# Latent attention by head, with values stationary in two column tiles and the head norm done over partitions

### What is the reference?

```python
# S = 512 tokens, 8 heads, value dimension 64, query/key dimension 96, query blocks of 128
def attend(args):
    qn, qr, blk = args
    s = jnp.einsum('bqhd,bkhd->bhqk', qn, k_nope) + jnp.einsum('bqhr,bkr->bhqk', qr, k_rope)
    q_idx = blk * Q_BLOCK + jnp.arange(Q_BLOCK)
    s = jnp.where(key_idx[None, :] <= q_idx[:, None], s.astype(jnp.float32) * scale, -jnp.inf)
    p = jax.nn.softmax(s, axis=-1).astype(v.dtype)
    return jnp.einsum('bhqk,bkhd->bqhd', p, v)

def _head_norm(h):
    return (hf * lax.rsqrt(jnp.mean(hf * hf, -1, keepdims=True) + RMS_EPS)).astype(h.dtype)

# a = attention output, h = mLSTM output
mix = jnp.concatenate([_head_norm(a).reshape(B, S, 512), h.reshape(B, S, 512)], -1) * out_g[l]
x = _layer_norm(DN_ALPHA * x + mix @ w_out[l], ln1_g[l], ln1_b[l])
y = _moe(x, ...)                                   # 64 experts, top 2
x = _layer_norm(DN_ALPHA * x + y, ln2_g[l], ln2_b[l])
```

### What does the change do?

The units go head by head: the four query tiles of head 0 (128, 256, 384 and 512 keys wide), then those of head 1, and so on. The transposed probabilities of a whole head are kept, in four buffers used in turn. After each pair of heads the values of the two heads are the stationary operands, 64 columns each in a column tile of its own, and the transposed probabilities are streamed over them. The result stands in PSUM as (head, value dimension) by token, which is the layout that the output projection reads, so the transposes of the normed tile are gone. ScalarE squares it, one matmul with a block matrix of 1/64 makes the mean squares over partitions, and eight-instruction groups (four matmuls against the identity) add the epsilon times the squared row sum, so that no division by the row sum is needed. ScalarE takes logarithm and exponential for the root, and VectorE scales PSUM by it and by the output gain into the operand of the projection. The output projection of token tile 0 now accumulates both its halves with the attention's last 128 features at the end.

```diff
-    for u in range(TT * H + 6):
+    for u in range(UNITS):                       # UNITS = TT * H + 7
...
-        if u >= 15 and (u - 15) % H == 0:
-            out.append((("mx", (u - 15) // H), "A"))
+        if u >= 12 and (u - 12) % 8 == 0:
+            out.append((("ot", (u - 12) // 8), "N"))
+        if u >= 14 and (u - 14) % 8 == 0:
+            out.append((("ms", (u - 14) // 8), "A"))
...
-                def mix_transposed(t):
-                    b = room(("mx", t))
-                    pe.wait_ge(mix_ready.sem, mix_ready.at(t + 1))
-                    for k in range(4):
-                        last = nc.tensor.transpose(b[:, k * P:(k + 1) * P], mix[t % 2][:, k * P:(k + 1) * P], ident)
+                def values(p):
+                    room(("ot", p))
+                    for i in range(2):
+                        pe.wait_ge(*empty(JOB[("pt", 8 * p + 4 * i + 3)]))
+                    for s in range(TT):
+                        for i in range(2):
+                            h = 2 * p + i
+                            last = nc.tensor.matmul(PB[VD * i:VD * (i + 1), NB + p % 2, s * P:S], mv[:, s, VD * h:VD * (h + 1)],
+                                                    PTh[h % 4][:, s:TT, s * P:(s + 1) * P], start=s == 0, stop=s == TT - 1,
+                                                    tile_position=(0, VD * i), skip_group_check=True)
                     done(last)
+                def mean_squares(p):
+                    b = room(("ms", p))
+                    pe.wait_ge(o_sq.sem, o_sq.at(p + 1))
+                    pe.wait_ge(o_eps.sem, o_eps.at(p + 1))
+                    nc.tensor.matmul(b, C("mean64"), osq[:, :], start=True, stop=False, skip_group_check=True)
+                    for t in range(TT):
+                        last = nc.tensor.matmul(b[:, t * P:(t + 1) * P], seps[:, t * P:(t + 1) * P], ident, start=False, stop=t == TT - 1,
+                                                skip_group_check=True)
+                    done(last)
...
-                    if 4 <= u < TT * H + 4:
-                        t, h = divmod(u - 4, H)
-                        if h == 0 and t >= 2:
-                            pe.wait_ge(o_read.sem, o_read.at(t - 1))
-                        pe.wait_ge(*empty(JOB[("pt", u - 4)]))
-                        for s in range(t + 1):
-                            last = nc.tensor.matmul(PB[:, 6 + t % 2, VD * h:VD * (h + 1)], PT[(u - 4) % 3][:, s * P:(s + 1) * P],
-                                                    mv[:, s, VD * h:VD * (h + 1)], start=s == 0, stop=s == t)
...
-                    if u >= 15 and (u - 15) % H == 0:
-                        mix_transposed((u - 15) // H)
+                    if u >= 12 and (u - 12) % 8 == 0:
+                        values((u - 12) // 8)
+                    if u >= 14 and (u - 14) % 8 == 0:
+                        mean_squares((u - 14) // 8)
...
+                    if t == 0:
+                        pe.wait_ge(*empty(JOB[("ot", 2)]))
+                        bs = [room(("out", t, h)) for h in range(2)]
+                        for h in range(2):
+                            for k in (4, 5, 6, 7, 0, 1, 2):
+                                nc.tensor.matmul(bs[h], XT[:, k, t * P:(t + 1) * P], w[h][:, k, :], start=k == 4, stop=False)
+                        pe.wait_ge(*empty(JOB[("ot", 3)]))
+                        for h in range(2):
+                            done(nc.tensor.matmul(bs[h], XT[:, 3, t * P:(t + 1) * P], w[h][:, 3, :], start=False, stop=True))
+                        return
...
+                def squares(p):
+                    act.wait_ge(*full(("ot", p)))
+                    nc.scalar.activation(osq[:, :], PB[:, NB + p % 2, :], ACT.Square).then_inc(*o_sq.up())
+                def root(p):
+                    b = take(("ms", p))
+                    if p:
+                        act.wait_ge(*empty(JOB[("ot", p - 1)]))
+                    nc.scalar.activation(o_scale, b, ACT.Ln, bias=biases[:, 3:4]).then_inc(*emptying(("ms", p)))
+                    act.wait_ge(*empty(JOB[("ms", p)]))
+                    nc.scalar.activation(o_scale, o_scale, ACT.Exp, scale=-0.5).then_inc(*o_rs.up())
...
+                    if u >= 13 and (u - 13) % 8 == 0:
+                        squares((u - 13) // 8)
+                    if u >= 14 and (u - 14) % 8 == 0:
+                        root((u - 14) // 8)
...
+                def eps_rows(p):
+                    dve.wait_ge(*empty(JOB[("s", 8 * p + 7)]))
+                    if p:
+                        dve.wait_ge(*full(("ms", p - 1)))
+                    for i in range(2):
+                        sums = ssum[:, 8 * p + 4 * i:8 * p + 4 * i + 4].unsqueeze(2).to_broadcast((P, TT, VD))
+                        last = V.scalar_tensor_tensor(seps.rearrange("p (t h e) -> p t h e", t=TT, h=2)[:, :, i, :], sums, RMS_EPS, sums,
+                                                      ALU.mult, ALU.mult)
+                    last.then_inc(*o_eps.up())
+                def head_norm(p):
+                    dve.wait_ge(o_rs.sem, o_rs.at(p + 1))
+                    V.scalar_tensor_tensor(XT[:, p, :], PB[:, NB + p % 2, :], vecT[:, p, 5:6], o_scale, ALU.mult, ALU.mult) \
+                        .then_inc(*emptying(("ot", p)))
...
+                    if u >= 12 and (u - 12) % 8 == 0:
+                        eps_rows((u - 12) // 8)
+                    if u >= 15 and (u - 15) % 8 == 0:
+                        head_norm((u - 15) // 8)
```

More of the change, by code:

```diff
@@ L61, in constants @@
     put("ones", np.ones((1, P)))
+    put("mean64", (i[:, None] // VD == i[None, :] // VD) / float(VD))
     put("future", np.concatenate([np.zeros((P, S - P)), np.where(i[None, :] > i[:, None], -BIG, 0.0)], 1))
@@ L76 @@
 CONST, CAT = constants()
-DVE_STEPS, ACT_STEPS = 174, 53
+DVE_STEPS, ACT_STEPS = 162, 49
+UNITS = TT * H + 7
 def jobs():
@@ L139, in banks @@
             b = NB + name[2]
+        elif name[0] == "ot":
+            b = NB + name[1] % 2
         elif name == "logit":
@@ L234, in hybrid_kernel @@
         Pm = [R4[:, 2048 + S * i:2048 + S * (i + 1)] for i in range(3)]
-        PT = [R4[:, 3584:3584 + S], krT[:, :], ckvT[:, :]]
+        PTh = [r.rearrange("p (t n) -> p t n", t=TT) for r in (R2[:, 0:4 * S], R2[:, 4 * S:8 * S], R4[:, 0:4 * S], R3[:, 0:4 * S])]
         smx = sb("smx", [P, TT * H])
         ssum = sb("ssum", [P, TT * H])
-        mnorm = sb("mnorm", [P, 4, H])
-        mix = [h[:, :, :].rearrange("p t e -> p (t e)") for h in hm]
+        osq, o_scale, seps = hsq, R3[:, 4 * S:5 * S], R3[:, 7 * S:8 * S]
         rtmp = R3[:, 7 * S:8 * S].rearrange("p (i n) -> p i n", i=4)
@@ L307, in hybrid_kernel @@
             "wr_in", "w_a", "w_qkvb", "w_v", "w_o", "out_stored", "arrived", "layer_open", "waited")}
-        n_of = {e: sum(1 for _, x in JOBS if x == e) for e in "AD"}
+        n_of = {e: sum(1 for _, x in JOBS if x == e) for e in "ADN"}
         bank_full = sig("bank_full", len(JOBS))
-        emptied = {"A": sig("emptied_by_act", n_of["A"]), "D": sig("emptied_by_dve", n_of["D"])}
+        emptied = {"A": sig("emptied_by_act", n_of["A"]), "D": sig("emptied_by_dve", n_of["D"]), "N": sig("heads_normed", n_of["N"])}
         def bank(name):
@@ L363, in hybrid_kernel @@
         p_ready = sig("p_ready", TT * H)
-        o_full = sig("o_full", TT)
-        o_read = sig("o_read", TT)
-        o_sq = sig("o_sumsq", TT)
+        o_sq = sig("o_squares", TT)
+        o_eps = sig("o_eps", TT)
         o_rs = sig("o_rstd", TT)
-        mix_ready = sig("mix_ready", TT)
         ln_var = sig("ln_var", 2 * TT)
@@ L504, in _ @@
                 sp.wait_ge(*full(("s", TT * H - 1)))
+                expert(main, 1, l, 1)
+                sp.wait_ge(*full(("ot", TT - 1)))
                 sp.dma_start(ln_gb[0][0], A["ln1_g"][bass.ds(l, 1)].to_broadcast((P, D))).then_inc(ln_in, 16)
                 sp.dma_start(ln_gb[0][1], A["ln1_b"][bass.ds(l, 1)].to_broadcast((P, D))).then_inc(ln_in, 16)
-                expert(main, 1, l, 1)
-                sp.wait_ge(*full(("mx", TT - 1)))
+                sp.wait_ge(*empty(JOB[("ot", TT - 1)]))
                 for i, name in enumerate(("w_gate", "w_up")):
@@ L820, in _ @@
                 pe.wait_ge(kr_copied.sem, kr_copied.at(2))
-                def mix_transposed(t):
-                    b = room(("mx", t))
-                    pe.wait_ge(mix_ready.sem, mix_ready.at(t + 1))
-                    for k in range(4):
-                        last = nc.tensor.transpose(b[:, k * P:(k + 1) * P], mix[t % 2][:, k * P:(k + 1) * P], ident)
-                    done(last)
-                for u in range(TT * H + 6):
+                def values(p):
[8 more added lines that the diff above has]
+                                                    tile_position=(0, VD * i), skip_group_check=True)
+                    done(last)
+                def mean_squares(p):
[7 more added lines that the diff above has]
+                    done(last)
```

(78 more changed lines are left out.)

2 lines of the change are left out of this document (removed).

### What does the profiler show before the change?

How to read it: one execution, slowest core, us unless ns; L and a number is a source line. 1 busy time by engine, 2 the same in 40 slices (tenths; PEclk the granted TensorE clock), 3 DMA queues, 4 the chain that set the end, 5 groups by cost and what they waited for, 6 DMA issues and landing times.

```text
span 1785.0 us, 39894 instructions
## 1 busy us (share of the span) xinstructions
PE 1527.7 (86%) x16232; PEld 970.4 (54%) x16232; DVE 868.7 (49%) x2221; ACT 361.2 (20%) x808; POOL 80.4 (5%) x66
## 2 busy tenths in 40 slices
PE   7999899769988888887599989985998887889883
PEld 4745575455564646464374457554565555465461
DVE  2143664456454545455415266446455554455545
ACT  1332442311111111111223244241110111111112
POOL 0000000400000000000200000030000000000002
PEclk9999989879999999999799997997999999999997
DMA  6204004349999999998220210423999999999991
GB/s 240 93 1 155 10 1 166 142 181 415 419 416 420 416 419 417 419 417 328 91 95 1 90 75 1 165 120 126 418 417 418 417 418 417 419 417 419 370 376 47
DMA packets 98563, 463.69 MB, mean 260 GB/s; under 512 B 12080, under 2 KB 14132, under 8 KB 64192
## 3 DMA queue, kind: packets, MB, share of 16 engines
q1 hardware_dynamic: 98496, 462.79, 64.3%
HBM read 460.67 MB, written 2.10 MB: 259 GB/s over the span
## 4 chain that ended last, share of the span: by engine, by line
PE 49%; DMA 32%; DVE 8%; SPq 4%; issue 3%; ACT 2%; POOL 1%; DVEq 0%; ACTq 0%
DMA ring<-in_w_down 32%; PE PB L683 9%; PE PB L632 8%; PE PB L698 6%; PE PB L864 6%; SPq L451 4%; PE PB L642 3%; PE PB L590 3%; PE PB L832 2%; PE PB L610 2%; PE PB L847 2%; PE PB L797 1%; PE PB L839 1%; PE PB L754 1%; PE PB L784 1%
## 5 line engine op out<-in xcount | busy, mean ns | idle before, releaser
L610 PE MATMUL PB<-ring,XT 128*32 128x128 f32 x8576 | 265.1, 280 | 51.6 <-DMA ring<-in_w_up 44.6
L1254 DVE TENSOR_TENSOR X<-X,PB 128x512 f32<-128x512 f32 x272 | 186.9, 687 | 249.0 <-PE PB L642 249.0
L610 PEld LDWEIGHTS PB<-ring,XT 128*32 128x32 f32 x8576 | 236.4, 112 | 90.4 <-DMA ring<-in_w_up 50.0
L642 PE MATMUL PB<-XT,R 128*128 128x512 f32 x544 | 261.8, 619 | 0.0
L590 PE MATMUL PB<-R 128*128 128x128 bf16 x3264 | 196.9, 224 | 35.8 <-issue 17.5
L590 PEld LDWEIGHTS PB<-R 128*128 128x128 bf16 x3264 | 191.4, 101 | 45.1 <-issue 45.1
L642 PEld LDWEIGHTS PB<-XT,R 128*128 128x128 f32 x544 | 83.6, 188 | 179.8 <-DVE X L1254 133.7
L632 PE MATMUL PB<-ring,R 128*32 128x512 f32 x1072 | 135.7, 638 | 51.5 <-DMA ring<-in_w_down 49.3
L683 PE MATMUL PB<-ring,XT 128*128 128x260 f32 (+2 forms) x512 | 158.1, 471 | 0.7 <-DVE vecT L1274 0.6
L937 ACT ACTIVATE R<-PB 128x64 f32<-128x64 f32 x136 | 30.5, 224 | 503.2 <-PE PB L610 503.2
L683 PEld LDWEIGHTS PB<-ring,XT 128*128 128x128 f32 x512 | 97.9, 192 | 60.0 <-issue 52.0
(11 more groups left out here) (233 smaller groups left out, 1475.7 us busy)
## 6 DMA issues: line engine op xcount, KB each, us to landing
ring<-in_w_gate SPq DMA_DIRECT2D x132, 1024.0 KB, 18.9
ring<-in_w_up SPq DMA_DIRECT2D x132, 1024.0 KB, 20.4
ring<-in_w_down SPq DMA_DIRECT2D x132, 1024.0 KB, 20.0
ring<-in_w_in SPq DMA_DIRECT2D x6, 2048.0 KB, 8.5
ring<-in_w_out SPq DMA_DIRECT2D x4, 2048.0 KB, 10.5
ring<-in_w_in SPq DMA_DIRECT2D x2, 2080.0 KB, 13.9
ring<-in_w_in SPq DMA_DIRECT2D x2, 1664.0 KB, 8.6
X<-in_x SPq DMA_DIRECT2D x4, 512.0 KB, 6.8
```

Source lines behind the costliest of these rows:

```text
L610: last = nc.tensor.matmul(PB[32 * j:32 * j + 32, 2 + q % 2, 0:P], xgT[:, k * P + CAP * q:k * P + CAP * (q + 1)], w[:, :, k, :, j, :], star ...
L642: nc.tensor.matmul(PB[:, 6 + half, :], WT[:, t * P:(t + 1) * P], ysb[:, 512 * half:512 * (half + 1)], start=True, stop=True).then_inc(path ...
L1254: V.tensor_tensor(a, a, PB[:, 6 + half, :], ALU.add).then_inc(path.added[half], 1)
```

### How fast was the old version?

| | |
|---|---|
| measured times, us | 1791.77 median of 3 (1789.79 to 1793.73) |
| the profiled execution's own time, us | 1787.31 |
| its span, us | 1785.0 |
| TensorE matmul busy | 1527.7 us, 86% |
| VectorE busy | 868.7 us, 49% |
| ScalarE busy | 361.2 us, 20% |
| the chain that ended last | PE 49%, DMA 32%, DVE 8% |
| attention units, first layer | 216.8 to 276.28 us, 59.5 us |
| attention units, second layer | about 1072 to 1131.3 us, 59.3 us |

### Did it help?

Run time went down by 0.7%.

The kernel after takes 1777.87 us (median of 6, 1776.76 to 1780.47) against 1790.78 us for the kernel before beside it (median of 6): ratio 0.993, 95% interval 0.9915 to 0.9945, so 12.9 us or 0.7% faster.

A forecast was written before the change was run, and what follows sets the result against it. TensorE's own work was taken to bound the attention units. Some 3 us saved a layer, against 3 to 3.5 us of new waits, with the clock loss unchanged, gave a forecast of 1790.5 us, range 1780 to 1800.

The forecast's parts named there:

- What bounds the stretch: Attention units: TensorE busy 56.8 of 59.5 us a layer, so its own work bounds them; savings count once per layer.
- What the instructions cost: TensorE in the units, per layer at full clock: removed and added instructions priced, saving some 3 us before new waits.
- Two column tiles: Streamed values, 64 instructions over 2 x 10240 columns: overlapping tiles should halve 17.2 us to about 9 to 10.
- The mean squares: Added TensorE work per layer: 8 passes of 0.43 us and 32 short instructions of 0.118, 7.2 us.
- The waits behind the last pair: Before the output projection: about 1.5 us bare, another 0.5 for the last copies; the rest hides behind 12 us of projection.
- The net of it all: Units, per layer: some 3 us saved by TensorE, taken back by new waits of 3 to 3.5 us.
- The lower clock left in on both sides: Units, 219.7 to 239.9 us: about 20 us at the lower clock, costing some 10 us, assumed unchanged by the change.

### Why was the prediction wrong?

**The main cause.** The gain is TensorE's clock. Measured from the first scores to the output projection, the kernel before lost 10.1 and 10.5 us in its two layers at 1.2 GHz, and the kernel after 0.0 and 3.2 us. The work of the same stretch grew, from 49.4 and 47.9 us to 51.0 and 50.5 us. The two together make -13.2 us, against -12.9 us measured. Over whole executions the mean time lost to the clock fell from 112.3 to 95.6 us, while the rest rose from 1676.3 to 1680.8 us.

**What bounds the stretch: right.** It was said that TensorE's own work bounds the attention units and that a microsecond there counts once a layer. The units became 8.4 and 4.7 us shorter, 13.1 us together, and the kernel 12.9 us.

**What the instructions cost: near, with two terms off.** Two column tiles were reckoned to overlap, for 9 to 10 us a layer; the values took 2.30 us a pair, 9.3 us with the last pair's 2.38. The Trainium skill, on the page "TensorE: Matmul & The Clock Gate", Part 3 under "The mechanism", has matmuls in different tiles of the array overlap. The trace agrees: 2560 columns in two passes, one tile after the other, would take 4.3 us at 0.43 us for 512 columns, and they took 2.30. The mean squares were put at 7.2 us a layer and measured 8.0 (1.10 + 0.89 us a pair). The waits behind the last pair were put at 2 us a layer and measured 2.75 (1.14 + 0.88 + 0.73 us). The net of it all was put at nothing; the work in fact rose by 1.6 and 2.6 us a layer.

**The lower clock left in on both sides: this step failed.** The prediction read the 20 us at 1.2 GHz as following from a sparse stretch ahead of the scores that the change leaves as it is, and so left a loss of 10 us a layer in on both sides. The sparse stretch is where the clock falls: with its gaps filled by useless matmuls it no longer fell there. But how long it then stays down is no fixed cost; it depends on what comes next. With the eight 128-key units of the first query tile next, the kernel before stayed down for 20.5 us in both layers. With 384-key units next it was back after 6.9 and 3.5 us, and with the same narrow units' scores widened to 512 useless columns there was no early low stretch in the first layer and one of 6.9 us in the second. The kernel after, whose units alternate between 128 and 512 keys, had none in the first layer and 6.9 us in the second.

**Why the old order drops again.** In each of these three altered kernels with the old order the clock also fell later in the units, in both layers, and the row of narrow units is not what made it fall. With the gaps filled, the narrow units ran at 2.4 GHz; the clock fell at 233.0 us, behind a wait of TensorE of 1.49 us, and stayed down for 27 us, so the kernel lost 13.9 and 13.4 us and took 1800.5 us. With the narrow row in third place it fell at 243.5 us, behind a wait of 1.52 us and 3.5 us ahead of the first narrow scores, and the kernel took 1800.7 us. Both waits are for a copy that VectorE makes late, because the head norm of a whole query tile stands ahead of it in its queue. TensorE at full speed runs into that; at half speed, as in the kernel before, it shows no wait there. In the kernel after, no wait between the first scores and the last pair is longer than 0.53 us.

**Which part of the change does it.** With the order by head, the old stationary form of the values and without the new dense matmuls, 42 us on end ran at 2.4 GHz. So neither the streamed values nor the mean squares are what keeps the clock up in the body. The streamed values pay for the mean squares: with the old form in the new order, the kernel took 1808.4 us, each pair 4.41 us instead of 2.30. They also shorten the drop at the last pair, which stands behind waits of 1.14 and 0.88 us: it lasted 13.7 us in both layers with the old form. With the streamed form there was none in the kernel after, and 3.5 us in each layer in the same kernel with filled gaps, so the streamed form does not rule it out.

**A busy record is not enough.** The prediction had a row for this and did not use it: from 238 to 240 us TensorE was busy for 2.00 us at a granted clock of 0.52. Over the longer stretch from 220 to 238 us it shows as busy for all 18 of 18 us and the clock stays at 0.50. The Trainium skill, "TensorE: Matmul & The Clock Gate", Part 1 under "What's actually happening", has the throttled clock as the default state, which activity releases. A busy record by that rule should have released it; the trace shows that it did not, and here the measurement decides. In that stretch the loads of stationary operands were busy for 15.70 of the 18 us, and in the 51.0 us of the kernel after for 28.65. That share does not settle it either: with 384-key units first, four microseconds ran at 2.4 GHz with loads busy for 3.56 of them.

**What stays open.** What exactly brings the clock back is not settled, and that a wait makes the clock fall was tried only on the gaps ahead of the scores; for the later drops it is read from their place. Units of 384 keys did so within 6.9 us when they came first, and not in the twenty-odd microseconds they ran at the lower clock in the kernel with filled gaps, where only units of 512 keys did. Nor is it settled which half of the new order keeps the body of the units free of drops, the mixed widths or the missing 1.5 us wait for VectorE: the old order with its head norm split up or issued later was not run. The other untried case is the streamed values in the old order. The windows are of one execution of each kernel, and its two layers already differ.

### What carries over to other kernels?

Where a stretch is bound by TensorE, split its length by the granted clock before pricing a change: length times (1 - clock) is a term of its own, and a change of order or of the shape of instructions can move it more than the instruction count does. Do not take a low stretch for a fixed cost because a gap stands ahead of it: look at what runs inside it, for that set whether it lasted 20.5 us or under 7 us here. Then look for the next wait that a full-speed TensorE would run into. Useless work in a gap is a cheap test of whether that gap makes the drop, but no cure: it put 10 us on the old kernel (interval 1 to 12 us) and left the units of the reordered one as long as they were (105.2 and 104.8 us).

### What did the runs show of the hardware?

- At 1.2 GHz TensorE stayed for 20 to 27 us although its records had no idle time (20.00 busy of 20.00 us from 236 to 256 in the old kernel with filled gaps). In the order by head it came back within 7 us wherever it fell at the start of the units.
- Every drop seen in the units of these traces stands just behind a wait of TensorE of at least 1.1 us, as that of 1.49 us ahead of 233.0 us. Not every such wait made one: the first layer of the kernel after has 1.16 and 1.31 us ahead of its scores, and the clock stayed at 1.00.
- Useless columns bought clock, but no time over both layers: with 512 instead of 128 columns in eight score matmuls, the units lost 1.8 and 8.4 us instead of 10.1 and 10.5, and took 58.4 and 64.3 us instead of 59.5 and 58.5 us.
- Filling a gap can cost time: the drop moved from 219.4 to 233.0 us, behind a wait that had not shown before, and lasted 27 us instead of 20.5, so the loss rose from about 10 to about 13.6 us a layer.
